# One matmul of 128 columns in place of two of 64 for products with 68 moving columns

## The chip, the cores and the metric

The kernel runs on the 8 cores of one Trainium2 chip, each with its own tensor engine (PE), vector engine (DVE), scalar engine (ACT), GpSimd (POOL) and sync engine (SP, which here only issues transfers). The metric is the device time of the slowest core, in microseconds.
## The reference, cut to what matters

One decoder layer for 512 prompt tokens and 8 x 4 sample tokens with the same weights:

```
z = rmsnorm(x) @ w_in                     # q, k, v of two attentions, forget gate, two output gates
m = sigmoid(ga) * (of @ w_o_fox) + sigmoid(gb) * (od @ w_o_dsw)
h = x + m @ w_out
u = rmsnorm(h)
y = h + (silu(u @ w_gate) * (u @ w_up)) @ w_down      # hidden size 2816, model size 1024
```

`of` and `od` are the outputs of a forgetting attention and of a dilated sliding-window attention, 8 heads of 64 each. Everything is float32.

## The kernel before

Each core owns 64 prompt tokens and the 4 tokens of one sample: 68 columns (`OW`). Keys and values it computes for all 516 tokens; queries, gates, the output projections and the whole feed-forward part only for its own 68. Activations lie transposed, features in the partitions and tokens in the columns, so in all products for the own tokens a tile of the weight matrix, 128 inputs x 128 outputs, is the stationary operand and the 68 columns are the moving one. The helper `narrow` (lines 787 to 791) makes each of these products. It takes the 128 output columns of a tile as two groups of 64: two matmuls with 64 stationary columns each, one to PSUM partitions 0 to 63 and one to 64 to 127, with the same moving operand.

The products that go through `narrow`, in 128x128 tiles: the queries of both attentions, 32 tiles each (branch `q` of the job loop), the four gate blocks, 32 each (`gate_tiles`), the two attention outputs, 64 together, and `w_out`, 64 (`half_block`), gate and up of the feed-forward part, 22 units of 16 tiles (the loop over `MF`), and down, 16 units of 11 tiles (the last loop): 848 tiles, so 1,696 matmuls and 3,392 MATMUL records.

The order on PE is written out by hand. First come the jobs of the list `JOBS`: keys of the first attention, queries 0, a few small jobs (`r`, `f`), the values of the first attention, `ft`, gates 0, the cumulative sum `c`, the keys of the second, queries 1, gates 1, values of the second, gates 2. A small matmul `mean` (line 838) for the normalisation of a job's keys or queries stands behind a later job, as `MEAN_AFTER` says. Then come scores and softmax, the sample's attention (with the tiles of gates 3 spread over it), the output projections, and the feed-forward part. Keys and values are computed with rounded weights (`w_rounded`, by ACT, line 439) and the rest (`w_rest`, by DVE, line 600), which is made one block ahead of its use.

Weights come in units of 1 MB (0.7 MB for down), issued by SP in the order of use into 16 places, each as soon as PE has used up the unit that was there before. PE waits for a unit's semaphore ahead of its first tile. Instructions are read from memory too, by a queue of their own (`q8 instruction`).

In the middle of the feed-forward part stand eight fp32 matmuls with 128 stationary columns and 68 moving ones, `meanw` by `sqh` (line 1068), which don't go through `narrow`.

Of the kernel before, what the change touches and what calls it, by code (L numbers as in the profile page):

```python
# [70 lines left out]
def program(nc, x, x_own, win, wo, wx, ff, dn, par, cst1, cst2, csel, cpage, pages, table, dk, dv, sk, sv,  # L71
# [4 lines left out]
    with ctx:  # L76
# [84 lines left out]
        def place_of(n):  # L161

            if n < U_FF:
                return n % RING
            e = (n - U_FF) % (RING + EXTRA)
            return RING + e if e < EXTRA else (U_WO + e - EXTRA) % RING
# [617 lines left out]
        def _(pe):  # L784
            mm = nc.tensor.matmul

            def narrow(out, w_, x_, start, stop):

                for g in range(0, 128, 64):
                    i = mm(out[g:g + 64], w_[:, g:g + 64], x_, start=start, stop=stop)  # L790
                return i
            pe.wait_ge(c1_in, 16)

            def keep_clock(n, b=7):
# [19 lines left out]
            def w_part(blk, k):  # L814

                return wh[:, k // 4, k % 4], ring_rest[place_of(2 * blk + k // 4)][:, k % 4]

            def w_whole(n, k):

                return unit_2d[place_of(n)][:, k * W:(k + 1) * W]  # L820
# [20 lines left out]
            def gate_tiles(j, tiles):  # L841

                n0 = 2 * (GA0, GA1, GB0, GB1)[JOBS[j][1]]
                for e in range(2):
                    wait_unit(pe, n0 + e)
                for m in tiles:
                    for k in range(KT):
                        i = narrow(gate_cols(j)[:, m * OW:m * OW + OW], w_whole(n0 + k // 4, k % 4)[:, m * 128:m * 128 + 128], xo[:, k],
                                   start=(k == 0), stop=(k == KT - 1))
                if m == 3:  # L850
                    i.then_inc(main_ps, 1)
# [27 lines left out]
            for j, job in enumerate(JOBS[0:-1]):  # L879
# [21 lines left out]
                elif kind == "q":  # L901
# [5 lines left out]
                    for m in range(4):  # L907
                        for k in range(KT):
                            i = narrow(bank[b][:, m * OW:m * OW + OW], w_whole(n0 + k // 4, k % 4)[:, m * 128:m * 128 + 128], xo[:, k],
                                   start=(k == 0), stop=(k == KT - 1))  # L910
                    i.then_inc(main_ps, 1)
                elif kind == "v":
# [4 lines left out]
                    for n, (a, e) in enumerate(PASSES):  # L917
                        for k in range(KT):
                            i = mm(bank[b][0:m], xpart[e][:, k, t * 128:t * 128 + m], w_part(blk[br], k)[a],  # L919
                                   start=(n == 0 and k == 0), stop=(n == 2 and k == KT - 1))  # L920
# [5 lines left out]
                elif kind == "f":  # L926
                    pe.wait_ge(wfl_ok, 1)
                    for n, (a, e) in enumerate(PASSES):
                        for k in range(KT):
                            for hf in range(2):  # L930
                                i = mm(bank[b + hf][0:H, 0:HN], wfs[:, a, k], xpart[e][:, k, hf * HN:hf * HN + HN],  # L931
                                       start=(n == 0 and k == 0), stop=(n == 2 and k == KT - 1))
# [6 lines left out]
                else:  # L939
# [3 lines left out]
                    for c in range(4):  # L943
                        out = bank[b][0:H, 128 * c:128 * c + 128]
                        i = mm(out, lf[:, c], ntri, start=True, stop=(c == 0))
                        if c:
                            i = mm(out, lf[:, 0] if c == 1 else lq[:, c - 2], ones_neg, start=False, stop=True)
# [5 lines left out]
            for n in range(2 * NP + 3):  # L953
# [3 lines left out]
                if 2 <= n < 2 * NP + 2:  # L957
# [4 lines left out]
                    for c in range(4):  # L962
                        i = nc.tensor.transpose(bank[3 + m % 2][:, c * 128:c * 128 + 128], P[m % 3][:, c * 128:c * 128 + 128], ident)  # L963
# [9 lines left out]
                if n >= 3:  # L973
# [5 lines left out]
                    for c in range(4):  # L979
                        for j in range(2):  # L980
                            i = mm(bank[5 + m % 2][64 * j:64 * j + 64, 0:OWN], vr[:, br, c, c0 + 64 * j:c0 + 64 * j + 64], PT[m % 2][:, c, 64 * j:64 * j + 64],  # L981
                                   start=(c == 0), stop=(c == 3))
# [11 lines left out]
            for c in range(NP):  # L994
                i = mm(bank[7][32 * c:32 * c + 32, 0:DS], QS[:, c], kN[:, c], start=False, stop=True, skip_group_check=True)
            i.then_inc(ss_ps, 1)
            pe.wait_ge(dsw_in, 16 * (1 + NDW))
            for c in range(NP):
# [3 lines left out]
                i = mm(bank[2][32 * c:32 * c + 32, ND - 512:ND - 512 + DS], q, kN[:, NP + c], start=True, stop=True)  # L1002
# [13 lines left out]
            for br in range(2):  # L1016
                n = (NPG, NDW)[br]
                pe.wait_ge(spT_ok, 2 * br + 2)
                out = bank[(7, 2)[br]]
# [4 lines left out]
                for c in range(NP):  # L1024
                    i = mm(out[32 * c:32 * c + 2 * DS, 0:128], PS[br][0:DS, n, 8 * c:8 * c + 8], vs[:, br, 128 * c:128 * c + 128], start=False, stop=True)
# [7 lines left out]
            def half_block(n0, units, src, banks, half, done):  # L1033

                for m in range(4 * half, 4 * half + 4):
                    for k in range(2 * units):
                        if m == 0 and k % 2 == 0:
                            wait_unit(pe, n0 + k // 2)
                        if m == 0 and units == 4 and k % 4 == 0:
                            pe.wait_ge(m_ok, k // 4 + 1)  # L1040
                        at = (k % 2) * D + m * 128
                        i = narrow(bank[banks + half][:, (m % 4) * OW:(m % 4) * OW + OW], unit_2d[place_of(n0 + k // 2)][:, at:at + 128], src(k),
                                   start=(k == 0), stop=(k == 2 * units - 1))
                i.then_inc(done, 1)
# [8 lines left out]
            for m in range(MF):  # L1053
# [3 lines left out]
                w_ = unit_2d[place_of(U_FF + m)]  # L1057
                for e in range(2):
                    for k in range(KT):
# [3 lines left out]
                        i = narrow(bank[m % 4][:, e * OW:e * OW + OW], w_[:, at:at + 128], uT[:, k], start=(k == 0), stop=(k == KT - 1))  # L1063
                i.then_inc(f_ps, 1)
                if m == 0:
                    pe.wait_ge(hsq_ok, 2)
                    for k in range(KT):
                        i = mm(bank[6][:, 0:OW], meanw, sqh[:, k], start=(k == 0), stop=(k == KT - 1))
                    i.then_inc(hms_ps, 1)
            for m in range(KT):  # L1070
                if m >= 4:
                    pe.wait_ge(y_ok, m - 3)
                for e in range(2):
                    n = U_DN + 2 * m + e
                    wait_unit(pe, n)
                    for k in range(MF // 2):
                        if m == 0:
                            pe.wait_ge(hid_ok, e * (MF // 2) + k + 1)
                        i = narrow(bank[4 + m % 4][:, 0:OW], unit_2d[place_of(n)][:, k * 128:k * 128 + 128], hid[:, e * (MF // 2) + k],
                               start=(e == 0 and k == 0), stop=(e == 1 and k == MF // 2 - 1))  # L1080
# [109 lines left out]
```

## Time and profile before

| | |
|---|---|
| median of 3 runs | 364.05 us (361.42 to 365.15) |
| span of the profiled execution, slowest core | 355.9 us |
| spans of the 8 cores in it | 351.8 to 355.9 us |
| PE busy with matmuls | 83% of the span |
| DVE, ACT, POOL busy | 26%, 32%, 7% |
| moved by the DMA engines | 80.73 MB, 227 GB/s over the span |

The span goes from the first to the last instruction of the slowest core; the median is 8.15 us above it. PE is busy in nearly every part of the span, DVE and ACT mostly in its first 60%. The transfers fill the DMA engines in the first 45 us and then from about 180 us to 325 us.

How to read the rows below: a MATMUL record shows the stretch from the moment its operands are read to a modelled end, so records overlap one another and the mean duration of one (some 240 ns) is not its price. The price is the distance from start to start: a stretch of back-to-back records divided by their count.

### The profile page before, as it was taken

Reading aid. Unit: us, or ns where it says so; the run is one execution under the profiler, and the core shown is the slowest. Engines: PE = TensorE matmul, PEld = TensorE weight load, DVE = VectorE, ACT = ScalarE, POOL = GpSimd, SP = SyncE. Lnnn points to the kernel's source line nnn. Section 1 sums busy time; section 2 is a strip of 40 time slices with the busy share of each in tenths; the row PEclk is TensorE's granted clock in tenths of the full one; section 3 lists DMA queues with packets and bytes.
Section 4 is the critical chain, followed back from the end, with each engine's and each line's share of the span. In section 5 each row is a group of like instructions: output and inputs, shape, how many; then the busy total and the mean of one; then the engine's idle time right before and its main releaser. Section 6 shows DMA issues by size and latency. Waiting matters only on the chain.

```text
span 355.9 us, 9843 instructions; the slowest of 8 cores (351.8 to 355.9 us)
## 1 busy us (share of the span) xinstructions
PE 295.3 (83%) x4553; PEld 247.9 (70%) x4553; DVE 94.1 (26%) x207; ACT 113.7 (32%) x185; POOL 23.7 (7%) x45
## 2 busy tenths in 40 slices
PE   0689955999989998999979999777778658585897
PEld 0389954788589997787337647677778658585797
DVE  0893233310051457300131722011012111221200
ACT  3666675440321669411022614600140000000000
POOL 2135000010000000100351000000000000000000
PEclk9999996999999999899968999969898896989999
DMA  7999999791094019900399599999999999997600
GB/s 166 314 326 336 369 155 163 152 339 52 13 300 163 2 61 325 315 12 0 26 220 290 183 284 339 332 343 341 339 344 341 328 313 325 326 342 254 201 21 18
DMA packets 14793, 80.73 MB, mean 227 GB/s; under 512 B 2964, under 2 KB 3284, under 8 KB 8160
## 3 DMA queue, kind: packets, MB, share of 16 engines
q1 hardware_dynamic: 11568, 74.73, 67.1%
q0 software_dynamic: 1184, 4.23, 4.3%
q10 hardware_dynamic: 2000, 1.15, 2.1%
q8 instruction: 35, 0.57, 0.7%
q14 instruction: 6, 0.05, 0.1%
HBM read 79.26 MB, written 5.02 MB: 237 GB/s over the span
## 4 chain that ended last, share of the span: by engine, by line
PE 72%; issue 13%; DVE 8%; ACT 4%; DMA 3%; SPq 0%; ACTq 0%
PE psum L790 30%; PE psum L919 16%; PE psum L858 11%; PE psum L838 3%; DMA x_whole<-x 3%; DVE w_rest L600 3%; PE psum L809 3%; DVE x_rest L610 2%; PE psum L931 2%; PE psum L811 1%; ACT w_rounded L439 1%; PE psum L963 1%; PE psum L981 1%; DVE x_squared L607 1%; PE psum L1000 1%
## 5 line engine op out<-in xcount | busy, mean ns | idle before, releaser
L790 PE MATMUL psum<-normed,unit_place 128*64 128x68 f32 x1408 | 53.1, 244 | 21.0 <-issue 20.9
L790 PEld LDWEIGHTS psum<-normed,unit_place 128*64 128x64 f32 x1408 | 51.3, 157 | 22.7 <-issue 22.3
L790 PE MATMUL psum<-x_own_normed,unit_place 128*64 128x68 f32 x768 | 28.1, 236 | 10.6 <-issue 10.2
L790 PEld LDWEIGHTS psum<-x_own_normed,unit_place 128*64 128x64 f32 x768 | 26.2, 148 | 6.3 <-issue 5.4
L600 DVE TENSOR_TENSOR w_rest<-unit_place,w_rounded 128x2048 fp32r<-128x2048 f32 x8 | 18.3, 2287 | 31.0 <-ACT w_rounded L439 30.9
L584 ACT ACTIVATE ffn_sigmoid<-ffn_gate_and_up 128x68 f32<-128x68 f32 x22 | 5.6, 259 | 62.9 <-DVE ffn_gate_and_up L771 62.9
L790 PE MATMUL psum<-hidden,unit_place 128*64 128x68 f32 x704 | 21.3, 223 | 1.7 <-issue 1.7
L790 PEld LDWEIGHTS psum<-hidden,unit_place 128*64 128x64 f32 x704 | 21.1, 137 | 1.9 <-issue 1.9
L771 DVE TENSOR_TENSOR ffn_gate_and_up<-psum,rstd 128x136 f32<-128x136 f32 x22 | 6.5, 299 | 59.4 <-PE psum L790 53.8
L919 PE MATMUL psum<-w_rounded,x_rounded 128*128 128x512 f32 (+1 forms) x80 | 21.9, 418 | 0.0
L919 PE MATMUL psum<-w_rest,x_rounded 128*128 128x512 f32 (+1 forms) x80 | 20.2, 395 | 0.0
L919 PE MATMUL psum<-w_rounded,x_rest 128*128 128x512 f32 (+1 forms) x80 | 20.2, 394 | 0.0
L858 PE MATMUL psum<-x_rounded,w_rounded 128*128 128x258 f32 x128 | 17.9, 292 | 1.2 <-ACT w_rounded L439 0.7
L858 PE MATMUL psum<-x_rounded,w_rest 128*128 128x258 f32 x128 | 17.3, 285 | 1.6 <-DVE w_rest L600 1.6
L858 PEld LDWEIGHTS psum<-x_rounded,w_rounded 128*128 128x128 f32 x128 | 16.3, 190 | 3.1 <-ACT w_rounded L439 2.0
L919 PEld LDWEIGHTS psum<-w_rounded,x_rounded 128*128 128x128 f32 (+1 forms) x80 | 14.4, 180 | 5.4 <-issue 0.5
L858 PEld LDWEIGHTS psum<-x_rounded,w_rest 128*128 128x128 f32 x128 | 16.1, 189 | 2.0 <-DVE w_rest L600 2.0
L708 DVE CUSTOM_DVE_ANT_0 probs<-psum,consts_masks 128x512 f32<-128x512 f32 x8 | 5.5, 691 | 44.7 <-PE psum L811 42.1
L858 PE MATMUL psum<-x_rest,w_rounded 128*128 128x258 f32 x128 | 17.0, 283 | 0.0
L919 PEld LDWEIGHTS psum<-w_rest,x_rounded 128*128 128x128 f32 (+1 forms) x80 | 13.4, 167 | 5.2
L919 PEld LDWEIGHTS psum<-w_rounded,x_rest 128*128 128x128 f32 (+1 forms) x80 | 13.4, 167 | 5.2 <-issue 0.2
L858 PEld LDWEIGHTS psum<-x_rest,w_rounded 128*128 128x128 f32 x128 | 16.1, 189 | 0.0
(205 smaller groups left out, 368.9 us busy)
## 6 DMA issues: line engine op xcount, KB each, us to landing
unit_place<-ff SPq DMA_DIRECT2D x22, 1024.0 KB, 22.0
unit_place<-win SPq DMA_DIRECT2D x20, 1024.0 KB, 17.3
unit_place<-dn SPq DMA_DIRECT2D x16, 704.0 KB, 10.6
unit_place<-wo SPq DMA_DIRECT2D x4, 1024.0 KB, 12.1
unit_place<-wx SPq DMA_DIRECT2D x4, 1024.0 KB, 15.2
x_whole<-x SPq DMA_DIRECT2D x4, 516.0 KB, 11.5
win_k<-sk SPq DMA_DIRECT2D x1, 2040.0 KB, 38.3
win_v<-sv SPq DMA_DIRECT2D x1, 2040.0 KB, 50.9
```

The source lines that it names most:

```text
L439: nc.scalar.copy(wh[:, q % 2], ring_raw[place_of(n)]).then_inc(wh_ok, 1)
L584: nc.scalar.activation(sg[:, m % 2], gu[:, m % 2, 0], ACT.Sigmoid).then_inc(sg_ok, 1)
L600: V.tensor_tensor(ring_rest[s], ring_raw[s], wh[:, q % 2].bitcast(f32), ALU.subtract).then_inc(wl_ok, 1)
L610: V.scalar_tensor_tensor(xl[:, k], xs[:, k], g1[:, k:k + 1], xh[:, k].bitcast(f32), ALU.mult, ALU.subtract).then_inc(xl_ok, 1)
L708: step.done(V.tensor_tensor_reduce(P[n % 3], score_bank(n), pmask[n // NP], 1.0, NEG, ALU.add, ALU.max, mx[n % 3]))
L771: V.tensor_tensor(gu[:, m % 2], bank[m % 4][:, 0:2 * OW].rearrange("p (e n) -> p e n", n=OW), rstd2.rearrange("p (a n) -> p a n", a=1).to_ ...
L790: i = mm(out[g:g + 64], w_[:, g:g + 64], x_, start=start, stop=stop)
L809: i = mm(score_bank(n), QB[:, n], kT[:, n, 0:TP], start=True, stop=(n >= NP))
L838: i = mm(bank[b + hf][:, 0:n], w_, src[:, hf * HN:hf * HN + n], start=True, stop=True)
L858: i = mm(bank[bank_of(j) + hf][:, 0:HN], w_part((KF, KDW)[br], k)[a][:, m * 128:m * 128 + 128], xpart[e][:, k, hf * HN:hf * HN + HN], star ...
L919: i = mm(bank[b][0:m], xpart[e][:, k, t * 128:t * 128 + m], w_part(blk[br], k)[a], start=(n == 0 and k == 0), stop=(n == 2 and k == KT - 1))
L931: i = mm(bank[b + hf][0:H, 0:HN], wfs[:, a, k], xpart[e][:, k, hf * HN:hf * HN + HN], start=(n == 0 and k == 0), stop=(n == 2 and k == KT ...
```

## The change

The helper `narrow` makes one matmul of a tile, with all 128 stationary columns, which writes its 128 PSUM partitions at once. Nothing else in the program is different; all waits stay where they are.

```diff
             def narrow(out, w_, x_, start, stop):
 
-                for g in range(0, 128, 64):
-                    i = mm(out[g:g + 64], w_[:, g:g + 64], x_, start=start, stop=stop)
-                return i
+                return mm(out, w_, x_, start=start, stop=stop)
             pe.wait_ge(c1_in, 16)
```

On PE, at the first job that goes through `narrow` (queries 0; `unit_place_98` and `_99` are the places that hold its two weight units), the kernel before has after the last keys of that stage:

```order
L858 MATMUL psum<-x_rest,w_rounded 128x258 x16
L838 MATMUL psum<-qk_squared_114,consts_first 128x258 x2
L790 MATMUL psum<-x_own_normed,unit_place_98 64x68 x8
L790 MATMUL psum<-x_own_normed,unit_place_99 64x68 x8
L790 MATMUL psum<-x_own_normed,unit_place_98 64x68 x8
L790 MATMUL psum<-x_own_normed,unit_place_99 64x68 x8
```

And the changed kernel has there:

```order
L856 MATMUL psum<-x_rest,w_rounded 128x258 x16
L836 MATMUL psum<-qk_squared_114,consts_first 128x258 x2
L789 MATMUL psum<-x_own_normed,unit_place_98 128x68 x4
L789 MATMUL psum<-x_own_normed,unit_place_99 128x68 x4
L789 MATMUL psum<-x_own_normed,unit_place_98 128x68 x4
L789 MATMUL psum<-x_own_normed,unit_place_99 128x68 x4
```

Each run of matmuls has half as many, with an output of 128 partitions by 68 instead of 64 by 68; lines behind the helper stand two lower. On PE at the head of the feed-forward part, with the eight `meanw` products between the first unit and the second, the kernel before has:

```order
L790 MATMUL psum<-normed,unit_place_104 64x68 [waits merge_normed]
L790 MATMUL psum<-normed,unit_place_104 64x68 x23
L1068 MATMUL psum<-h_squared,consts_first 128x68 [waits merge_squared]
L1068 MATMUL psum<-h_squared,consts_first 128x68 x7
L790 MATMUL psum<-normed,unit_place_105 64x68 [waits w_in9]
L790 MATMUL psum<-normed,unit_place_105 64x68 x31
```

And the changed kernel:

```order
L789 MATMUL psum<-normed,unit_place_104 128x68 [waits merge_normed]
L789 MATMUL psum<-normed,unit_place_104 128x68 x11
L1066 MATMUL psum<-h_squared,consts_first 128x68 [waits merge_squared]
L1066 MATMUL psum<-h_squared,consts_first 128x68 x7
L789 MATMUL psum<-normed,unit_place_105 128x68 [waits w_in9]
L789 MATMUL psum<-normed,unit_place_105 128x68 x15
```

A unit of the feed-forward part goes from 32 matmuls to 16, each now of the same shape as those of line 1068. The waits stand on the same tiles.

## Rows read from the trace of the kernel before

**Rows 1.** The page: span, busy time, shares of the chain, the instruction queue.
```profile
span 355.9 us, 9843 instructions; the slowest of 8 cores (351.8 to 355.9 us)
PE 295.3 (83%) x4553; PEld 247.9 (70%) x4553; DVE 94.1 (26%) x207; ACT 113.7 (32%) x185; POOL 23.7 (7%) x45
PE 72%; issue 13%; DVE 8%; ACT 4%; DMA 3%; SPq 0%; ACTq 0%
q8 instruction: 35, 0.57, 0.7%
```

**Rows 2.** PE groups by line and shape: names, shapes, count | busy us, mean ns | idle.
```profile
L790 PE MATMUL psum<-normed,unit_place 128*64 128x68 f32 x1408 | 53.1, 244 | 21.0 <-issue 20.9
L790 PE MATMUL psum<-hidden,unit_place 128*64 128x68 f32 x704 | 21.3, 223 | 1.7 <-issue 1.7
```

**Rows 3.** Windows, line 790 only: length, PE busy, PEld busy, clock, DMA, GB/s.
```profile
337.00:345.00 8.00, 8.00 (x278) 8.00 (x276) 1.00 0.07 22
234.00:239.00 5.00, 5.00 (x94) 5.00 (x92) 0.50 1.02 352
```

**Rows 4.** Timeline of PE around the `meanw` products: start, length, records.
```profile
257.70 2.00 PE L1068 MATMUL psum<-h_squared,consts_first 128*128 128x68 f32 x16
259.63 3.88 PE L790 MATMUL psum<-normed,unit_place 128*64 128x68 f32 x122
```

**Rows 5.** The chain that ended last, around queries 0: start, length, piece.
```profile
38.93 5.79 PE psum L858 x48
44.72 0.87 PE psum L838 x4
45.59 3.93 PE psum L790 x127
49.52 7.62 issue
57.41 2.02 PE psum L838 x4
```

**Rows 6.** Waits of PE: who for whom, us, times, longest.
```profile
PE psum L790 <- issue: 39.6, 18, 7.6
```

**Rows 7.** The same chain, from gates 2 to the end.
```profile
181.58 2.69 PE psum L790 x43
...
186.77 4.09 PE psum L790 x84
...
225.07 0.51 PE psum L790 x12
...
241.73 0.45 DVE merge_parts L755
...
255.16 0.45 DVE residual L761
...
272.92 4.00 PE psum L790 x127
...
333.93 19.64 PE psum L790 x617
```

**Rows 8.** Windows: length, PE, PEld, DVE, ACT, POOL busy (count), clock, DMA share, GB/s.
```profile
27.30:44.70 17.40, 17.40 (x137) 17.17 (x138) 5.07 (x9) 10.94 (x13) 4.78 (x5) 1.00 1.20 354
259.70:333.90 74.20, 51.58 (x1393) 50.02 (x1393) 14.63 (x66) 8.74 (x26) 0.00 (x0) 0.89 0.96 316
333.90:353.60 19.70, 19.63 (x656) 19.48 (x655) 1.60 (x8) 0.00 (x0) 0.00 (x0) 1.00 0.13 47
```

**Rows 9.** Timeline of PE: `c` and the keys after it, later gates 1.
```profile
100.32 0.60 PE L945 MATMUL psum<-consts_masks,logf 128*8 128x128 f32 x4 [0.48 <-ACT gates L468]
...
102.52 1.68 PE L858 MATMUL psum<-x_rounded,w_rounded 128*128 128x258 f32 x12 [0.51 <-DVE w_rest L600]
...
136.93 4.03 PE L790 MATMUL psum<-x_own_normed,unit_place 128*64 128x68 f32 x128
142.99 0.75 PE L838 MATMUL psum<-qk_squared,consts_first 128*128 128x272 f32 x2 [2.03 <-ACT qk_rstd L463]
```

## The prediction

> **What bounds the kernel now.** I read the page first. PE is busy 83% of the span, and the chain that ended last runs over PE for 72% and over "issue" for another 13%; DVE, ACT and transfers together hold 15% [rows 1]. So the kernel is bound by PE, and what ends last is either a matmul or a stretch in which PE waits for nothing that the profile shows. Next, the groups by line: the records of line 790, `narrow`, are most of PE's list, and only they have issue gaps of weight, 21 us before the gate and up products alone [rows 2]. The waits put all of that down to 18 gaps, 39.6 us, up to 7.6 us each [rows 6].
>
> Then I asked what these gaps are. In the chain, queries 0 run 127 records in 3.93 us, then nothing for 7.62 us, and the last record comes after it [rows 5]. Gates 2, a job of 128 records, are broken after 43 of them, so the gaps do not fall on the bounds of a job, but the stretches between two gaps are again and again of 127 or 128 records, as the one at 272.92 [rows 7]: 256 instructions with the weight loads. The instruction queue brought 0.57 MB in 35 packets, 16.3 KB each, for 9,843 instructions on all engines [rows 1], so some 58 bytes for one and about 256 or a few more in a packet. I read the gaps as PE waiting for its next packet of instructions: it uses up one in 4 us, and while weights fill the DMA engines (96% of their time in the feed-forward part [rows 8]) the next takes longer. This is an inference from the spacing; no row names the releaser. The gaps cost twice: behind the longer ones the granted clock is at its lower level, 0.50, as in 234 to 239 us [rows 3], and its mean over gate and up is 0.89 [rows 8].
>
> In the last 20 us, the down products, DMA is nearly idle, there are no gaps, and PE alone sets the time [rows 7, 8].
>
> **The price of a tile.** Before: in 337 to 345 us at full clock, 278 records touch 8.00 us, some 8 of them begun before the window (a record lasts 223 ns [rows 2]), so 8.00/270 = 29.6 ns from start to start, 4 records, **118 ns for a tile** [rows 3]. At clock 0.50 the same form takes 5.00/(94-8) = 58 ns a record.
>
> After: the new form is in the trace already. Line 1068 has fp32, 128 stationary and 68 moving columns; its 16 records start at 257.70 and the next instruction at 259.63, with clock 1.00 and no wait between them, so 1.93/16 = 120.6 ns a record, 2 records, **241 ns for a tile** [rows 4]. I take this value. Bounds: below, if only the moving columns counted, line 838 (258 moving, 0.87/4 = 217 ns, so 0.84 ns a column) gives 57 ns a record and 114 a tile; above, nothing shows more at full clock. The keys of line 858, also 128 stationary columns, have a record in 5.79/48 = 120.6 ns with almost four times the moving columns [rows 5], and their weight loads are back to back (PEld busy 17.17 of 17.40 us [rows 8]); that fits with a weight load of 128 fp32 columns as the price. So the one matmul costs 123 ns a tile more than the pair: the pair's two halves go on side by side, the whole tile does not.
>
> On this the Trainium skill, "TensorEngine Tiling (Array Packing)", section "Key Properties", says that different tiles of the array can load weights and multiply in parallel, which speaks against this change; the trace agrees, since the pair makes 136 streamed columns per record twice in less time than one whole record takes. Its page "TensorE: Matmul & The Clock Gate", section "LDWEIGHTS (loading the stationary operand)", has the load at columns over 1.2 in ns; by that a record would cost an estimated 107 ns and a tile 213, and the sum below would be 19 us less in its last part. The row has 120.6, and I go by it.
>
> **What is taken away: the gaps.** Instructions for the 848 tiles fall from 6,784 to 3,392. A packet of 256 now lasts 128 x 120.6 ns = 15.4 us. The longest that any packet took before is 3.93 + 7.62 = 11.6 us [rows 5]. And line 858, 128 records in the same 15.4 us, ran through 27.3 to 44.7 us without a gap at 354 GB/s of transfers [rows 8]. So I cost the gaps of line 790 at zero after, and with them the half clock. Weights do not become the limit: some 3.5 us a unit now ((333.93 - 257.70)/22), 16 x 0.241 = 3.86 after, so PE asks for less.
>
> **The sum, by stretches**, on the profiled core:
> - Queries 0: before, 45.59 to 57.14, and then 3 us more than at full clock for what follows (line 838 takes 2.02 us where it took 0.87 [rows 5]; I take 2.1 in all). After, 32 x 0.241 = 7.7, no gap. 11.55 + 2.1 - 7.7 = **6.0 less**. DVE's `w_rest` for the values, behind this job's copy on ACT, stays ahead of the values, since jobs `r` and `f` stand between.
> - Gates 0: hidden now behind DVE's work on the next keys' weights; the cover is PE's waiting behind it, 0.48 + 0.51 us [rows 9]. The job grows by 3.9 us: **2.9 more**.
> - Queries 1 and gates 1: both grow by 3.7. Now PE waits 2.03 us for ACT at their end [rows 9]; ACT's chain starts with the end of queries 1 and is shifted too, but by less than the two. 7.4 - 2.0 = **5.4 more**.
> - Gates 2: 32 tiles with gaps and partly half clock before, 181.58 to 190.86, 9.3 us in all [rows 7]; 7.7 after at full clock, a little more if it stays low at first. **0 to 1.5 less, I take 0.**
> - Gates 3, the first two of four parts: 16 tiles x 0.123 = 2.0 longer, partly behind ACT: **1.4 more**.
> - From 225.07 us, the last two parts of gates 3, to the end of the down products at 353.57: 128.5 us before [rows 7]. After: 16 + 128 + 352 + 176 = 672 tiles x 0.2412 = 162.1, line 1068 1.9, and the two waits for DVE between the projections (two operations of 0.45 us at 241.73 and at 255.16 [rows 7], some 1.1 us each with the hand-over) stay: 166.2. **37.7 more**. Of it the down products, 19.64 us for what is left of 176 tiles, are 21 us, the rest is gate and up and the projections, where the gaps pay back most of the dearer tiles.
>
> Sum: -6.0 + 2.9 + 5.4 + 0 + 1.4 + 37.7 = +41. Span 355.9 + 41 = 397; with the 8.15 us between span and median, **405 us**. The other cores have the same work, with more or less issue gap each, so they should close up at that span. Own range of this case 396 to 411: 3% either way on the tile (120.6 is one stretch of 16), and 3 us on the early jobs.
>
> **Rivals.**
> - *A, the weight load hides.* The load of the next tile runs behind the matmul of this one, a record costs 57 ns and a tile 114, as before, and only the halved instruction stream is left: half of the gaps outside the feed-forward part (39.6 - 21.0 - 1.7 = 16.9 us [rows 2, 6]), and inside it no more than the 4% by which the DMA engines are short of full, 3 us. 364 - 8 - 3 = 353 us, faster. It decides from about 118 ns a tile less the gaps' share (39.6 us/848 = 47 ns): below 165 ns a tile the change wins. For it: line 838 at 258 moving columns shows no load at all in its 217 ns. Against it: line 1068 is the very form, at 241. 0.06. The skill's "TensorE: Matmul & The Clock Gate", in "Step-by-step: what each phase is for", lets the next load pass under the running matmul; that would give this rival, but the row does not show it for 68 columns.
> - *B, the gaps stay.* 3,392 instructions are 13 packets; at the mean gap of 39.6/18 = 2.2 us all would add 29 us (434), half of them 15 (420). It needs packets that take over 15.4 us. For it: a gap has no named cause. Against it: line 858 has none. 0.08.
> - *C, the lower clock.* Where weight loads set the pace, the matmuls fill only about half of the time, and the granted clock may fall to 0.50 in a long stretch. If half of the feed-forward part ran so, 127 us of tiles would grow by some 64: 469 us. For it: the clock is at 0.50 in places. Against it: those follow idle time, and line 1068 and its neighbours have 1.00. 0.07.
> - *D, the tile at 213 ns,* as by the page's rule: loads are paced by column alone, with no price besides. 28 ns x 672 = 19 us less: 386 us. The row's 120.6 may hold a start-up of the first record. 0.07.
>
> That the change doesn't take effect is excluded: the order shows the new shape in every row.
>
> **How the numbers follow.** Forecast 0.72, A 0.06, B 0.08, C 0.07, D 0.07. Range: from 390, below the forecast's own low end and towards D, to 418, most of B's half; outside lie A, C, and parts of B and D, 0.2. A measurement of this kernel tells about 1% (3.6 us) from no change. Faster by over 1%: A, most of it, 0.05. Within 1%: 0.02, A with the gaps coming back. Slower: 0.93.
>
> **What would show it.** Right: `narrow` with 1,696 records about 120 ns apart, PEld busy nearly all the time in the feed-forward part, issue gaps below 5 us, clock near 1.00 from 225 us on, down products at 42 us, a unit of gate and up at 3.9 us, DMA share in that stretch below 0.9. Wrong: records well below 110 ns apart (A, D), gaps that stay with the packets (B), a clock at 0.50 without idle time ahead of it (C).

## The result and the profile after

| | before | after |
|---|---|---|
| median | 363.16 us (4 runs, 361.42 to 365.15) | 388.19 us (4 runs, 387.04 to 391.69) |
| span of the profiled execution | 355.9 us | 389.9 us |
| spans of its 8 cores | 351.8 to 355.9 us | 379.9 to 389.9 us |

The change makes the kernel slower, by a factor of 1.072 (95% interval 1.064 to 1.080), 25 us. The forecast was 405 us with a range from 390 to 418: the direction held, and the size was too large. Some executions of before and of the variants have a die or single cores at a lower clock for a long stretch; ratios here leave them out.

The page of after (its groups are PE and PEld only: names, shapes, count | busy us, mean ns | idle):

```profile
span 389.9 us, 6451 instructions; the slowest of 8 cores (379.9 to 389.9 us)
PE 373.0 (96%) x2857; PEld 331.7 (85%) x2857; DVE 94.1 (24%) x207; ACT 114.0 (29%) x185; POOL 23.4 (6%) x45
q8 instruction: 22, 0.36, 0.4%
PE 91%; DVE 5%; DMA 3%; ACT 0%; issue 0%; SPq 0%
L789 PE MATMUL psum<-normed,unit_place 128*128 128x68 f32 x704 | 79.2, 275 | 0.1
L789 PE MATMUL psum<-hidden,unit_place 128*128 128x68 f32 x352 | 39.5, 275 | 0.0
```

Against [rows 1] and [rows 2]: 35 packets of instructions have become 22, the share of issue in the chain has gone from 13% to nothing, and PE is busy 96%. The gate and up products wait 0.1 us where they waited 21.0. What was to go has gone, on this core; two others keep small issue gaps of PE, core 0 of 0.4 us and core 3 of 1.5 us. The chain that ended last, of after (start, length, piece):

```profile
47.11 7.09 PE psum L789 x64
54.20 0.92 PE psum L836 x4
...
61.83 27.89 PE psum L917 x120
...
90.47 11.57 PE psum L789 x64
...
185.37 13.85 PE psum L789 x64
...
235.07 17.83 PE psum L789 x160
...
271.48 1.79 PE psum L1066 x16
273.26 114.36 PE psum L789 x1024
```

The last row has the price that matters: 114.36/1024 = 111.7 ns a record, two records and **223 ns for a tile**, in one unbroken stretch to the end of the down products. Two jobs of the same 64 records stand out: queries 0 take 7.09 us, gates 0 11.57 and gates 2 13.85. The windows of gates 2 on this core, and of the same job on core 5, which runs at the same place (length, PE, PEld, DVE, ACT, POOL busy, clock, DMA share, GB/s):

```profile
185.30:199.20 13.90, 13.90 (x66) 13.90 (x66) 1.46 (x5) 0.81 (x2) 5.68 (x14) 0.50 0.86 311
```
```profile
186.00:190.00 4.00, 4.00 (x39) 4.00 (x37) 0.88 (x5) 0.82 (x2) 3.04 (x6) 1.00 0.99 304
```

The first is core 2, at the lower level of the granted clock (0.50, so 1.2 GHz) throughout, the second core 5 at 2.4 GHz. PE had no idle time ahead of either. In gates 0 the clock of core 2 fell in the middle of the job, some 2.5 us after its start, with PE busy (0.4 us idle just ahead of the job):

```profile
92.00:95.00 3.00, 3.00 (x21) 3.00 (x20) 2.72 (x4) 2.15 (x4) 0.00 (x0) 0.68 0.92 303
95.00:102.00 7.00, 7.00 (x35) 6.88 (x35) 2.01 (x1) 0.00 (x0) 0.00 (x0) 0.50 0.41 170
```

Stage by stage, from row to row of the two chains on the profiled cores:

| stretch | forecast | measured |
|---|---|---|
| queries 0 to the first values | -6.0 | -6.9 (14.72 us from the start of queries 0, before 21.60) |
| first values to the second keys, gates 0 between | +2.9 | +8.0 |
| to the second values, queries 1 and gates 1 | +5.4 | +4.1 |
| to the end of gates 2 | 0 | +1.6 |
| sample attention, gates 3 | +1.4 | +1.6 |
| from 225.07, after from 235.07, to the end of down | +37.7 | +24.1 |
| sum | +41 | +32.5, and 1.5 that this core began later |

### The profile page after: what moved, and what is told of

It reads as the page before. It is cut to its first block, busy times and chain, and to the rows that moved or that the text cites. A ratio compares the mean times of both kernels' runs of the same rounds, so it can differ in the third digit from the quotient of the medians.

```text
span 389.9 us, 6451 instructions; the slowest of 8 cores (379.9 to 389.9 us)
## 1 busy us (share of the span) xinstructions
PE 373.0 (96%) x2857; PEld 331.7 (85%) x2857; DVE 94.1 (24%) x207; ACT 114.0 (29%) x185; POOL 23.4 (6%) x45
## 4 chain that ended last, share of the span: by engine, by line
PE 91%; DVE 5%; DMA 3%; ACT 0%; issue 0%; SPq 0%
PE psum L789 51%; PE psum L917 14%; PE psum L856 10%; PE psum L836 3%; DMA x_whole<-x 3%; PE psum L807 2%; DVE x_rest L610 2%; PE psum L929 1%; PE psum L809 1%; DVE w_rest L600 1%; PE psum L961 1%; PE psum L979 1%; DVE x_squared L607 1%; PE psum L1021 1%; PE psum L998 1%; PE psum L988 1%
## 5 line engine op out<-in xcount | busy, mean ns | idle before, releaser
L789 PE MATMUL psum<-normed,unit_place 128*128 128x68 f32 x704 | 79.2, 275 | 0.1
L789 PEld LDWEIGHTS psum<-normed,unit_place 128*128 128x128 f32 x704 | 78.8, 192 | 0.3 <-DVE normed L763 0.3
L789 PEld LDWEIGHTS psum<-x_own_normed,unit_place 128*128 128x128 f32 x384 | 54.4, 230 | 1.7 <-issue 1.0
L789 PE MATMUL psum<-x_own_normed,unit_place 128*128 128x68 f32 x384 | 55.0, 315 | 0.4 <-ACT sample_new_values L491 0.4
L789 PE MATMUL psum<-hidden,unit_place 128*128 128x68 f32 x352 | 39.5, 275 | 0.0
L789 PEld LDWEIGHTS psum<-hidden,unit_place 128*128 128x128 f32 x352 | 39.4, 192 | 0.0
L856 PEld LDWEIGHTS psum<-x_rounded,w_rounded 128*128 128x128 f32 x128 | 18.6, 215 | 3.1 <-ACT w_rounded L439 2.4
L856 PE MATMUL psum<-x_rounded,w_rounded 128*128 128x258 f32 x128 | 20.3, 317 | 0.8 <-ACT w_rounded L439 0.8
L917 PE MATMUL psum<-w_rounded,x_rounded 128*128 128x512 f32 (+1 forms) x80 | 20.6, 399 | 0.0
L917 PEld LDWEIGHTS psum<-w_rounded,x_rounded 128*128 128x128 f32 (+1 forms) x80 | 13.4, 167 | 5.0 <-issue 0.5
## 6 DMA issues: line engine op xcount, KB each, us to landing
unit_place<-win SPq DMA_DIRECT2D x20, 1024.0 KB, 18.5
```

The lines of the kernel that those rows point to most:

```text
L789: return mm(out, w_, x_, start=start, stop=stop)
L856: i = mm(bank[bank_of(j) + hf][:, 0:HN], w_part((KF, KDW)[br], k)[a][:, m * 128:m * 128 + 128], xpart[e][:, k, hf * HN:hf * HN + HN], star ...
```

## The experiments

They ran on four chips, each beside the kernel before: pairs in down, queries 0 whole, gate and up whole and the first mix on one (before: 361.35 us), the two clock tests and the second mix on another (362.23 us), the runs with 136 and 34 columns and the quarters on a third (362.74 us, one execution), the single 64 columns on a fourth. "The changed kernel" is after; it was not timed on these chips, so a difference from its 388 us is one between chips.

**Down in pairs again.**

```diff
+            def halves64(out, w_, x_, start, stop):
+                for g in range(0, 128, 64):
+                    i = mm(out[g:g + 64], w_[:, g:g + 64], x_, start=start, stop=stop)
+                return i
...
-                        i = narrow(bank[4 + m % 4][:, 0:OW], unit_2d[place_of(n)][:, k * 128:k * 128 + 128], hid[...],
+                        i = halves64(bank[4 + m % 4][:, 0:OW], unit_2d[place_of(n)][:, k * 128:k * 128 + 128], hid[...],
```

> The changed kernel, but the down products (176 tiles) are made in pairs of 64 columns again. Theory (a whole tile costs 223 ns because of its weight load, a pair 118, and without transfers in the way no instruction gap comes back): 176 x 0.105 = 18.5 us less than the changed kernel, about 369.5 us; the down stretch takes 21 us instead of 39.4. Rival (the changed kernel is slower by the lower clock in two early jobs, not by the tile): about 388 us, no change. Rival (the doubled instructions bring gaps back here too): down 21 us plus a gap every 128 records, about 380 us.

Measured: 371.95 us, 1.029 of before (1.021 to 1.037). Its chain ends so:

```profile
269.76 75.04 PE psum L789 x672
344.80 7.25 PE psum L793 x240
352.34 13.96 PE psum L793 x374
```

Down takes some 21.5 us with one break of 0.3, where it took 39.3. The ratio to before falls from 1.072 to 1.029, some 16 us of the 25 by which the change is slower, for a fifth of the tiles (the forecast was 18.5): the dearer tile is the cause where nothing was waited for. No gap of weight comes back with the doubled instructions while the DMA engines are nearly idle.

**Queries 0 whole, nothing else.**

```diff
-                            i = narrow(bank[b][:, m * OW:m * OW + OW], w_whole(...)
+                            i = (whole if j == 4 else narrow)(bank[b][:, m * OW:m * OW + OW], w_whole(...)
```

> The kernel before with only the queries-0 job whole. Theory (the 7.6 us gap is the next packet of instructions, which a slower job of half as many instructions gives time to arrive): the job takes 7.1 us instead of 4.0 plus 7.6, and the stretch after it runs at full clock; 4 to 6 us less than the kernel before, about 358. Rival (the gap belongs to something else that is late, such as a weight transfer or ACT): the gap stays, 363 or more.

Measured: 352.37 us, 0.974 of before (0.966 to 0.982), more than forecast. The job on the profiled core, in the timeline of PE, with what follows it:

```profile
45.87 7.26 PE L794 MATMUL psum<-x_own_normed,unit_place 128*128 128x68 f32 x64
52.96 1.09 PE L841 MATMUL psum<-qk_squared,consts_first 128*128 128x258 f32 x4
```

Before, the same two starts lay 11.8 us apart [rows 5], and the second job ran at half clock; here 7.1. The dearer form is a gain where PE would otherwise stand in such a gap. The gap did not move elsewhere: the others, 39.6 - 7.6 = 32.0 us before, are 33.1 us here.

**Gate and up whole, nothing else.**

```diff
-                        i = narrow(bank[m % 4][:, e * OW:e * OW + OW], w_[:, at:at + 128], uT[:, k], ...)
+                        i = whole(bank[m % 4][:, e * OW:e * OW + OW], w_[:, at:at + 128], uT[:, k], ...)
```

> The kernel before with only gate and up (352 tiles) whole. Theory: these take 352 x 0.223 = 78.6 us and lose their gaps, against 76 to 78 us before with gaps and half clock, so 0 to 3 us more than the kernel before, 363 to 366 us, with the share of issue in this stretch at zero. Rival (the gaps have another cause and stay): 80 + 20, about 385 us.

Measured: one execution of 365.30 us, as forecast, and five between 433 and 443 us, so no ratio is given. In the profiled execution the stretch has clock 1.00 and no gaps on the other cores (on core 3 it goes from 258.2 to 333.2 us). In each long execution one to three cores take some 70 us more. The profile caught one, core 7; its windows:

```profile
250.00:260.00 10.00, 8.68 (x84) 8.54 (x85) 0.88 (x2) 1.71 (x2) 0.00 (x0) 0.63 0.99 349
260.00:270.00 10.00, 10.00 (x49) 10.00 (x48) 0.30 (x1) 3.40 (x5) 0.00 (x0) 0.50 0.99 339
...
400.00:410.00 10.00, 10.00 (x89) 9.88 (x90) 1.71 (x8) 0.52 (x2) 0.00 (x0) 0.52 0.37 108
410.00:420.00 10.00, 10.00 (x344) 10.00 (x342) 0.92 (x4) 0.00 (x0) 0.00 (x0) 1.00 0.11 41
```

Behind a gap before the last `w_out` tiles (3.0 us) the clock falls to 0.50. Then come 150 us of whole tiles, PE busy without a break, and the clock stays at 0.50; the pairs of the down products begin at 407.3 us, and some 2 us later it is back at 1.00. Core 5 had a gap of 3.0 us at the same place and the same fall in the pairs behind it, but there the clock was back 0.9 us after whole tiles had taken over from the pairs. Neither theory had this. A new one: **whole tiles at 68 columns leave the clock at the level that they find, pairs bring it back.**

**The clock put to the test.** To the changed kernel a wait is added after the first gate and up unit, once, for 20 operations on ACT that serve nothing:

```diff
+            for r in range(20):
+                if r:
+                    act.wait_ge(gap_a, r)
+                nc.scalar.activation(gap_t, zg.rearrange("p c n -> p (c n)")[:, 0:400], ACT.Square).then_inc(gap_a, 1)
...
                 wait_unit(pe, U_FF + m)
+                if m == 1:
+                    pe.wait_ge(gap_a, 20)
```

> The changed kernel, with PE made to wait once, after the first gate and up unit, for a row of 20 idle operations on ACT: some 8 us without work on PE, then whole tiles only. Theory (a clock that has fallen to 0.50 does not come back while PE runs nothing but whole tiles, as in the stretch of 150 us on one core of the run with gate and up whole): the 512 tiles left stay at 0.50, 0.43 us each in place of 0.223: 8 + 107 us more than the changed kernel, about 500 us. Rival (the clock comes back after some us of dense work, as it does behind the gaps of the kernel before): 388 + 8 + 4 = 400 us.

The second has the same wait, and the four units behind it in pairs:

```diff
-                        i = narrow(bank[m % 4][:, e * OW:e * OW + OW], w_[:, at:at + 128], uT[:, k], ...)
+                        i = (halves64 if 1 <= m < 5 else narrow)(bank[m % 4][:, e * OW:e * OW + OW], w_[:, at:at + 128], uT[:, k], ...)
```

> The same wait, but the four units behind it (64 tiles) are made in pairs of 64 columns, then whole tiles again. Theory (pairs bring the clock back, and whole tiles keep it where it is): 0.50 for some 5 us, then 1.00 to the end; 388 + 8 + 4 - 64 x 0.105 = 393 us. Rival (after an idle stretch it is chance, or the wait itself, that holds the clock down): about 490 us, as the other.

Measured: 507.71 us and 397.07 us, one execution each; the wait was 13.3 us in both. The chain after the wait, of the first and of the second:

```profile
284.92 218.71 PE psum L794 x1024
```
```profile
282.47 10.30 PE psum L798 x256
292.77 100.21 PE psum L794 x896
```

And a window of the first, then windows of the second:

```profile
400.00:500.00 100.00, 100.00 (x471) 100.00 (x470) 5.31 (x24) 1.30 (x5) 0.00 (x0) 0.50 0.12 39
```
```profile
282.50:287.00 4.50, 4.50 (x80) 4.50 (x82) 0.57 (x3) 1.64 (x3) 0.00 (x0) 0.50 0.22 89
287.00:289.00 2.00, 2.00 (x62) 2.00 (x59) 0.09 (x1) 0.00 (x0) 0.00 (x0) 0.81 0.41 66
289.00:292.70 3.70, 3.70 (x128) 3.63 (x125) 1.33 (x6) 0.52 (x2) 0.00 (x0) 1.00 0.94 314
293.00:390.00 97.00, 97.00 (x871) 97.00 (x870) 13.74 (x63) 4.67 (x18) 0.00 (x0) 1.00 0.50 163
```

With whole tiles alone the clock never returns: 213.6 ns a record to the end, 104 us more for these 1024 records (218.71 against 114.36) behind one idle stretch of 13.3. With 64 tiles in pairs it returns while they run, and the whole tiles after them keep it, at 111.8 ns. All eight cores show the same in both runs. So one half of the theory stands, with two executions behind it: pairs brought the clock back where whole tiles did not. The other half, that whole tiles keep a clock of 1.00, holds in the long stretches only. In gates 0 of the changed kernel it fell under them on three cores, and why is not known. The Trainium skill, "TensorE: Matmul & The Clock Gate", in "Why this matters for your kernels", advises to keep the engine busy without a pause to get the full clock. Here PE was busy for 218 us by the profile and did not get it, so what kind of matmul it is busy with counts too.

**What a record's 111.7 ns are.** Three runs change one size in the down products. 136 moving columns instead of 68:

```diff
+                        c0 = max(e * (MF // 2) + k - 1, 0) * OW
-                        i = narrow(bank[4 + m % 4][:, 0:OW], ..., hid[:, e * (MF // 2) + k],
+                        i = narrow(bank[4 + m % 4][:, 0:136], ..., hid.rearrange("p k n -> p (k n)")[:, c0:c0 + 136],
```

> The changed kernel, with 136 moving columns (two neighbouring tiles of the hidden activations) in place of 68 in the 176 down products; the second 68 output columns are never read and the first 68 are a neighbour's, so y is not the layer's result. 
34 columns, in the changed kernel and in the kernel before (the same edit with `0:34`):

> The changed kernel, with 34 moving columns in place of 68 in the down products; the other half of the own tokens is left out there. Theory (load sets the pace): a record stays at 111.7 ns, down at 39.3 us. Rival (load and matmul follow each other): 128 + 68 cycles and a few, 83 ns, down 29 us.

> The kernel before (pairs of 64), with 34 moving columns in place of 68 in the down products; half of the own tokens is left out there. Theory (the load of 64 columns, two cycles a column, 142 cycles for two records side by side, sets the pace of the pair too): 29.6 ns a record as before, down at 20.9 us. Rival (in pairs the matmul of 136 cycles sets the pace): clearly less, down to 25 ns or below, down under 18 us.

And the first 64 output columns of a tile alone, one matmul of 64 stationary columns:

> The changed kernel, with only the first 64 output columns of each tile made in the down products (one matmul of 64 stationary columns a tile, always to partitions 0 to 63); the other 64 outputs are left out. Theory (a pair is two matmuls side by side, each with a load of 128 cycles and a matmul of 136): one alone takes as long as the pair, 352 records 57 to 60 ns apart at full clock, down about 20 to 21 us for half the outputs. Rival (the two of a pair follow each other, 71 cycles each): 29.6 ns a record, down 10.4 us. Where the clock falls to 0.50 in this stretch, the records lie twice as far apart.

Measured, as rows: the chain of the first; windows of line 789 of the second, at either level; a window of line 790 of the third; the timeline of the fourth.

```profile
268.36 115.88 PE psum L789 x1024
```
```profile
343.00:345.00 2.00, 2.00 (x20) 2.00 (x20) 1.00 0.62 144
355.00:410.00 55.00, 55.00 (x260) 55.00 (x259) 0.50 0.02 5
```
```profile
350.00:370.00 20.00, 20.00 (x381) 20.00 (x379) 0.50 0.05 15
```
```profile
343.81 21.04 PE L789 MATMUL psum<-hidden,unit_place 128*64 128x68 f32 x352
```

- 136 columns: of the 115.88 us, 672 records of gate and up take 75.1, so 352 records of down take 40.8, 116 ns each. Twice the columns for 4% more. That the load and the matmul follow each other (168 ns) is out.
- 34 columns: some 113 ns a record at full clock (2.00 us with 20 records, of which 2.4 began before), 213 at 0.50. Half the columns save nothing. The weight load of 128 fp32 columns sets the pace: 213 ns at 1.2 GHz are 256 cycles, two a column, and 111.7 at 2.4 GHz the same and 5 ns.
- 34 columns in pairs: 20.00/(381 - 7) = 53.5 ns at 0.50, against 58 of the pair with 68 [rows 3]. That is 8% less: in a pair load (2 x 64 cycles) and matmul (2 x 68) are nearly equal. No stretch of it ran at full clock.
- 64 columns alone: (21.04 - 0.22)/351 = 59.3 ns a record, twice the pair's 29.6. So down took 21 us for half the outputs, as long as the pair takes for all. The two of a pair do lie side by side, loads included.

In both runs with 34 columns the clock was at 0.50 in most of down: in the first of them it fell in mid-stretch without any idle time, at about 346.7 us on the profiled core and 2 to 5 us into down on all eight, and the kernel took 418.27 us with less work than the changed one. In the other, in pairs, it had fallen at a gap, and the pairs of 34 did not bring it back.

**Four quarters of 32 columns**, so twice the instructions of before (`range(0, 128, 32)` and `g:g + 32` in `narrow`).

> The kernel before, with each tile in four matmuls of 32 columns: twice the instructions, the same arithmetic. Theory (the gaps are packets of 256 instructions that take some 6.9 us on the mean while weights fill the transfers): a gap after every 128 records again, so gate and up have 22 packets in place of 11, 22 x 6.9 = 150 us in place of 76; the whole kernel near 460 us, the instruction queue near 60 packets. Rival (the gaps belong to weight units or other waits): as many gaps as before, gate and up 76 to 85 us, the whole kernel 365 to 385.

Measured: 468.30 us, one execution. Its page and the waits of PE:

```profile
q8 instruction: 62, 1.02, 0.9%
L790 PE MATMUL psum<-normed,unit_place 128*32 128x68 f32 x2816 | 56.7, 247 | 42.9 <-issue 42.3
L790 PE MATMUL psum<-hidden,unit_place 128*32 128x68 f32 x1408 | 24.9, 231 | 16.5 <-issue 16.5
```
```profile
PE psum L790 <- issue: 113.7, 48, 10.1
```

48 gaps, where before had 18 [rows 6], for the same arithmetic, weights and waits: the gaps come with instructions, not with weight units. The total came near the 460 of the theory by luck: gate and up took 99.6 us for 22 packets, 4.5 each and not 6.9 (150 us), the early jobs and down more than I had counted. In down, with little moved, the rows of the chain show a steady beat:

```profile
455.44 2.10 PE psum L790 x128
457.54 1.36 issue
458.90 2.10 PE psum L790 x127
461.00 1.75 issue
```

So a packet took 3.5 to 3.9 us here even without a load on the DMA engines. The pair, at 4.0 us a packet, is only just slower than that, and the whole tile, at 14.3, far above.

**The two forms mixed.** A tile alone is cheapest in pairs, an instruction is used best by whole tiles. Every second unit whole uses 192 instructions in 5.76 us:

```diff
+            def whole(out, w_, x_, start, stop):
+                return mm(out, w_, x_, start=start, stop=stop)
...
-                        i = narrow(bank[m % 4][:, e * OW:e * OW + OW], w_[:, at:at + 128], uT[:, k], ...)
+                        i = (whole if m % 2 == 0 else narrow)(bank[m % 4][:, e * OW:e * OW + OW], w_[:, at:at + 128], uT[:, k], ...)
```

with queries 0 whole as above:

> The kernel before with queries 0 whole and every second unit of gate and up whole (even m), all else in pairs. Theory: two units take 3.57 + 1.9 = 5.5 us of PE for 192 instructions, so a packet of 256 lasts 7.3 us, more than the 6.9 that it took on the mean before; then the transfers (two units in 6.2 us) or PE bound the stretch, 68 us instead of 76. With 4 to 6 us from queries 0: about 350 us. Rival (a gap follows each packet whatever its length): 360 us or more.

Measured: 347.42 us in one execution; in the five others (354.63 to 359.40) two to four cores had a lower clock, so no ratio. With the projections mixed too (the first attention's tiles whole, and half of the `w_out` tiles):

> The kernel before with queries 0 whole, every second unit of gate and up whole, and in the projections the fox half and half of the w_out tiles whole, all else in pairs. Theory: as the run with the first two of these (undisturbed runs near 347 us, the gate and up stretch 5.76 us for two units with no gap), and 3 to 5 us less from the projections' gaps: 343 to 346 us. Rival (the whole tiles there are met by a low clock and cost what the gaps gave): 348 us or more.

Measured: 345.89 us, **0.953 of before (0.948 to 0.958)**: faster than both kernels. Its chain in the feed-forward part, and its waits of PE:

```profile
255.59 2.04 PE psum L790 x64
257.64 3.72 PE psum L794 x32
261.36 2.04 PE psum L790 x64
263.40 3.72 PE psum L794 x32
```
```profile
PE psum L790 <- issue: 4.6, 3, 3.6
PE psum L794 <- issue: 1.8, 1, 1.8
```

Two units in 5.76 us without a gap, at full clock on all eight cores and 331 GB/s in that stretch, where before took 6.9. A change of form costs about 0.14 us (3.72 against 32 x 0.1117 = 3.57).

## Why the prediction was wrong

- **What bounds the kernel, what the gaps are, and that they go**: held. Share of issue 13% to 0; the quarters and queries 0 tie the gaps to the number of instructions. That the low clock goes with the gaps did not hold, see early jobs. That they are the fetch itself is still an inference, as no row names a releaser.
- **The price of a tile, "1.93/16 = 120.6 ns a record, 241 ns for a tile"**: this is the step that failed. The kind of cost was right and its size too large: 111.7 ns and 223. The 16 records stood between pairs of 64, and the 1.93 us held 0.14 for a change of form, as the second mix shows again. After, where all neighbours are whole, they take 1.79 us (111.9 each). The range allowed 3% on the tile, and it was off by 7%; that term and the 3 us for the early jobs give 397 to 413, and not the 396 to 411 that I wrote. On 672 tiles that is 12 us of the last stretch, and with them +37.7 becomes 25.7, measured 24.1. Line 858 with its 120.6 seemed to confirm the number and did not: it has 258 moving columns. Rival D, 386 us, had the tile at 213 and a chance of 0.07; its number is the nearest to the 388.19, but by luck, for it has the tile 10 ns too low and the error of the next point in it. By the Trainium skill's "TensorE: Matmul & The Clock Gate", section "LDWEIGHTS (loading the stationary operand)", the load would take an estimated 107 ns; the trace has 111.7 at 2.4 GHz, and 213 at 1.2 GHz, so the load goes with the granted clock.
- **"with the 8.15 us between span and median"**: a second error, of 6.3 us. I took one execution's span and the median of others for a fixed distance. In every run that shows both, the time is 1.8 to 2.1 us above the slowest core's span (391.69 against 389.9). So the profiled execution of before was a short one, of some 357.7 us, where the four timed ones took 361.42 or more; what made it short is not known.
- **Early jobs**: the terms were right to 2 us, but for gates 0 and gates 2. There the clock was at 0.50, through most of gates 0 and all of gates 2 on this core, some 4.5 and 6.8 us more than at 7.09. I had the gaps as the cause of the low clock, and so its end with theirs. It also fell with no idle time ahead, and then whole tiles did not lift it. Cores 5 and 7 had it in gates 0 alone, cores 1, 4 and 6 in gates 2 alone, core 3 in the last part of gates 2, core 0 in neither; their spans are 379.9 to 383.8 us. 397, less 12 for the last stretch and 2 for the other tiles, is 383. The trace of before had a warning that I passed over when I wrote of rival C that the low clock follows idle time. Here PE is busy with the scores of the attention, and no idle time stands ahead of them:

```profile
176.00:178.00 2.00, 2.00 (x5) 0.74 (x4) 0.86 (x4) 0.14 (x1) 1.70 (x2) 0.91 1.39 83
178.00:180.00 2.00, 2.00 (x3) 0.50 (x3) 1.19 (x5) 1.39 (x4) 1.50 (x2) 0.50 1.16 66
```

- **Rival C** had a fall in a long stretch of whole tiles. In the last 150 us there was none at 68 columns on any core, though its sign, 0.50 without idle time ahead, came in the early jobs. What costs much is that whole tiles fail to return from 0.50. The changed kernel escapes this loss only because it enters its last 150 us at full clock. The run with the idle stretch shows what it would cost: 104 us.
- **A and B** are refuted: 136 columns show a load that paces the record, and no gap of weight stays.

Together: the sum by stretches was 8.9 us too high (41.4 against 32.5), made up of 12 too much for the tile in the last stretch and 1.6 for the rest of it, and of 4.7 too little for the early jobs, where the clock was low. 405.4 - 8.9 - 6.3 (distance) + 1.5 (later start) = 391.7 us is the profiled execution, the longest of the four; their median is 3.5 lower, at 388.19.

## What to carry to other kernels

Price an fp32 matmul with few moving columns by its weight load, and take the price from a stretch whose neighbours have the same form, not from a short burst between others. Count instructions as well as time: where PE's instructions arrive late, a slower form with fewer of them can win, and a mix of the two forms won here by 4.7%. Before such a form takes over a long stretch, ask at what clock it begins, for here it did not raise it.

## What the runs showed that I had not expected

- Whole fp32 tiles with 68 moving columns kept the clock at 0.50 for 218 us of unbroken work, and at 1.00 for 114 us; while 64 tiles in pairs ran it rose within 7 us. In gates 0 it fell under whole tiles with 68 columns, and with 34 it fell from 1.00 in dense work on all eight cores.
- So a kernel can get slower by leaving out work: down with half the moving columns made it 418.27 us in place of 388.
- One job made whole saved 9 us of 361 where I had counted 4 to 6. From the start of queries 0 to the first values the two profiled cores differ by 6.9 (21.60 and 14.72). The rest was not settled.
